# Transformer step with experts: earlier loads, reordered routing steps and no barrier ahead of the first expert

## What was changed

The router weights and their halves get memory of their own. They are loaded first on POOL's queue after two small steps at the kernel's start and split there by ScalarE and VectorE. `rawx` moves behind the buffers of the experts, so that it no longer shares memory with `ehTh` and `ehTl`; SP loads units 4 to 7 when the last residual is added and the retention states are stored. VectorE splits one unit (not two) ahead of the routing. The comparisons and the products with the softmax weights are made for all three tiles in one operation each; the subtraction for the softmax comes after the marks; softmax and the weights of units 1 to 3 come after the first ids. The ranks have a signal of their own, and the counts go to another bank with a second one. The barrier ahead of the pick is gone, with POOL's drain. TensorE's dummy matmuls are changed: three new ones behind the logits, five instead of eleven behind the counts, twenty new ones ahead of the first turn. The lines that touch only names are cut.

```diff
@@ sbuf
+            wr = sb("wr", [P, DK, 8])
+            wrh = sb("wrh", [P, DK, 8], f32r)
+            wrl = sb("wrl", [P, DK, 8], f32r)
...
-                    moe["rawx"] = sb("rawx", [P, ERING], f32, a)
                     moe["xtok"] = nw
...
                     moe["warm"] = sb("warm", [P, 1], f32, a)
+                    moe["rawx"] = sb("rawx", [P, ERING], f32, a)
@@ dve_moe
-                dve.wait_ge(wr_hi, 1)
-                v.tensor_tensor(moe["wrl"][:], moe["wr"][:], moe["wrh"][:].bitcast(f32), ALU.subtract).then_inc(wr_made, 1)
-                for n in range(2):
-                    expert_lo(dve, v, 0, n)
+                expert_lo(dve, v, 0, 0)
...
-                v.tensor_tensor(R[:, 1, :, 0:1], R[:, 2, :, 1:2], R[:, 2, :, 0:1], ALU.subtract).then_inc(route_made, 1)
                 link(v.tensor_copy(R[:, 3], moe["ix"][:]))
-                io = cst("iota")[:, 0:8]
-                for t in range(NT):
-                    for c2 in range(2):
-                        last = v.tensor_scalar(R[:, 6 + c2, t, :], io, R[:, 3, t, c2:c2 + 1], None, ALU.is_equal)
+                io = cst("iota")[:, 0:8].unsqueeze(1).to_broadcast([P, NT, 8])
+                for c2 in range(2):
+                    last = v.tensor_tensor(R[:, 6 + c2], io, R[:, 3, :, c2:c2 + 1].to_broadcast([P, NT, 8]), ALU.is_equal)
                 link(last)
                 v.tensor_tensor(R[:, 10], R[:, 6], R[:, 7], ALU.add).then_inc(route_made, 1)
-
-                dve.wait_ge(lg_exp, 1)
-                link(v.tensor_scalar(R[:, 4, :, 0:1], R[:, 1, :, 0:1], 1.0, None, ALU.add))
-                link(v.reciprocal(R[:, 5, :, 0:1], R[:, 4, :, 0:1]))
-                link(v.tensor_tensor(R[:, 5, :, 1:2], R[:, 5, :, 0:1], R[:, 1, :, 0:1], ALU.mult))
-                for t in range(NT):
-                    for c2 in range(2):
-                        last = v.tensor_scalar(R[:, 8 + c2, t, :], R[:, 6 + c2, t, :], R[:, 5, t, c2:c2 + 1], None, ALU.mult)
-                link(last)
-                v.tensor_tensor(moe["cmb"][:], R[:, 8], R[:, 9], ALU.add)
-                expert_lo(dve, v, 0, 2)
-                expert_lo(dve, v, 0, 3)
+                v.tensor_tensor(R[:, 1, :, 0:1], R[:, 2, :, 1:2], R[:, 2, :, 0:1], ALU.subtract).then_inc(route_made, 1)
 
                 dve.wait_ge(rank_psum, 1)
...
-                for cc in range(1 + CHUNKS_OVER):
-                    last = v.tensor_scalar(moe["posc"][:, :, 8 * cc:8 * cc + 8], R[:, 11], -1.0 - P * cc, None, ALU.add)
-                link(last)
-                barrier(pool_too=True)
+                link(v.tensor_scalar(moe["posc"][:, :, 0:8], R[:, 11], -1.0, None, ALU.add))
...
                 pick(0, 0)
-
+                list_ids(0)
                 for cc in range(1, 1 + CHUNKS_OVER):
-                    last = v.tensor_scalar(moe["over"][0:1, 8 * (cc - 1):8 * cc], psum[1][0:1, NT * 8:NT * 8 + 8],
+                    v.tensor_scalar(moe["posc"][:, :, 8 * cc:8 * cc + 8], R[:, 11], -1.0 - P * cc, None, ALU.add)
+                dve.wait_ge(rank_psum, 2)
+                for cc in range(1, 1 + CHUNKS_OVER):
+                    last = v.tensor_scalar(moe["over"][0:1, 8 * (cc - 1):8 * cc], psum[3][0:1, 0:8],
                                            float(P * cc), None, ALU.is_gt)
...
                 v.tensor_copy(moe["extra"][:], moe["sorted"][:]).then_inc(extra_listed, 1)
-                list_ids(0)
+                dve.wait_ge(lg_exp, 1)
+                link(v.tensor_scalar(R[:, 4, :, 0:1], R[:, 1, :, 0:1], 1.0, None, ALU.add))
+                link(v.reciprocal(R[:, 5, :, 0:1], R[:, 4, :, 0:1]))
+                link(v.tensor_tensor(R[:, 5, :, 1:2], R[:, 5, :, 0:1], R[:, 1, :, 0:1], ALU.mult))
+                for c2 in range(2):
+                    last = v.tensor_tensor(R[:, 8 + c2], R[:, 6 + c2], R[:, 5, :, c2:c2 + 1].to_broadcast([P, NT, 8]), ALU.mult)
+                link(last)
+                v.tensor_tensor(moe["cmb"][:], R[:, 8], R[:, 9], ALU.add)
+                for n in range(1, AHEAD):
+                    expert_lo(dve, v, 0, n)
@@ pe_moe
                 last.then_inc(lgT_psum, 1)
+                idle_work(3, 7)
...
-                idle_work(9, 6)
-                pe.wait_ge(route_made, 2)
+                idle_work(9, 7)
+                pe.wait_ge(route_made, 1)
                 one = moe["r"][:, 10]
...
+                last.then_inc(rank_psum, 1)
                 for t2 in range(NT):
-                    last = mm(psum[1][:, 8 * NT:8 * NT + 8], ones, one[:, t2, :], start=(t2 == 0), stop=(t2 == NT - 1))
+                    last = mm(psum[3][:, 0:8], ones, one[:, t2, :], start=(t2 == 0), stop=(t2 == NT - 1))
                 last.then_inc(rank_psum, 1)
-                idle_work(11, 6)
-                barrier(pool_too=True)
+                idle_work(5, 7)
...
                 pe.wait_ge(extra_listed, 1)
+                idle_work(20, 5)
                 turn(0)
                 idle_work(5, 5)
@@ sync
                     if n == 4:
-                        sp.wait_ge(pick_made, 1)
+                        sp.wait_ge(x1_made, 12)
+                        sp.wait_ge(state_stored, 32 * DEPTH)
                     expert_load(0, 0, n)
@@ gpsimd
+                g.dma_start(wr[:], w_router[0].rearrange("(k p) n -> p k n", p=P)).then_inc(wr_loaded, 16)
                 load_bias(0)
...
                         pool.wait_ge(rows_filled, 16)
-                        pool.wait_ge(x1_made, 12)
-                        g.dma_start(moe["wr"][:], w_router[0].rearrange("(k p) n -> p k n", p=P)).then_inc(wr_loaded, 16)
...
                         pool.wait_ge(o_stored, 16)
-                        g.drain().then_inc(pool_phase, 1)
                         g.memset(half[:, 1:2], -0.5).then_inc(o_made, 2)
@@ scalar
+                act.wait_ge(wr_loaded, 16)
+                s.activation(wrh[:], wr[:], ACT.Copy).then_inc(wr_hi, 1)
                 squares(0, mix[0], lambda t: (x_rest if t else x_loaded, 16))
...
-                        act.wait_ge(wr_loaded, 16)
-                        s.activation(moe["wrh"][:], moe["wr"][:], ACT.Copy).then_inc(wr_hi, 1)
...
-                        act.wait_ge(route_made, 1)
+                        act.wait_ge(route_made, 2)
...
-                        barrier(pool_too=True)
@@ vector
+                dve.wait_ge(wr_hi, 1)
+                v.tensor_tensor(wrl[:], wr[:], wrh[:].bitcast(f32), ALU.subtract).then_inc(wr_made, 1)
                 make_modrow(0)
```

More of the change, by code:

```diff
@@ L205, in hybrid_step @@
         dve_chain, pool_chain, act_chain = sem("dve_chain"), sem("pool_chain"), sem("act_chain")
-        pe_phase, act_phase, dve_phase, pool_phase = (sem(n) for n in ("pe_phase", "act_phase", "dve_phase", "pool_phase"))
+        pe_phase, act_phase, dve_phase = (sem(n) for n in ("pe_phase", "act_phase", "dve_phase"))
         ids_made, xtok_full, fetch_begun = sem("ids_made"), sem("xtok_full"), sem("fetch_begun")
@@ L507, in extra_items, with dve_moe @@
                 return ns.snap(count), ns.snap(cur, min_val=0, max_val=EXPERTS * (1 + CHUNKS_OVER) - 1)
-            def dve_moe(dve, v, link, barrier):
+            def dve_moe(dve, v, link):
                 R = moe["r"]
-                dve.wait_ge(wr_hi, 1)
-                v.tensor_tensor(moe["wrl"][:], moe["wr"][:], moe["wrh"][:].bitcast(f32), ALU.subtract).then_inc(wr_made, 1)
-                for n in range(2):
-                    expert_lo(dve, v, 0, n)
+                expert_lo(dve, v, 0, 0)
                 for t in range(NT):
@@ L726, in pe_dense, with pe_moe @@
                 down_block(5, DENSE - 2, DENSE - 1, 0, False, True)
-            def pe_moe(pe, mm, mm3, barrier, idle_work):
+            def pe_moe(pe, mm, mm3, idle_work):
                 tr = nc.tensor.transpose
@@ L733, in pe_moe @@
                 for k in range(DK):
-                    last = mm3(psum[0][0:8, 0:TOK], moe["wrh"][:, k, :], moe["wrl"][:, k, :],
+                    last = mm3(psum[0][0:8, 0:TOK], wrh[:, k, :], wrl[:, k, :],
                                moe["hTh"][:, k, :], moe["hTl"][:, k, :], k == 0, k == DK - 1)
                 last.then_inc(lgT_psum, 1)
+                idle_work(3, 7)
                 pe.wait_ge(lgT_made, 1)
@@ L746, in pe_moe @@
                     for t2 in range(t + 1):
-                        mm(psum[1][:, 8 * t:8 * t + 8], cst("upper") if t2 == t else ones, one[:, t2, :],
-                           start=(t2 == 0), stop=(t2 == t))
+                        last = mm(psum[1][:, 8 * t:8 * t + 8], cst("upper") if t2 == t else ones, one[:, t2, :],
+                                  start=(t2 == 0), stop=(t2 == t))
+                last.then_inc(rank_psum, 1)
                 for t2 in range(NT):
-                    last = mm(psum[1][:, 8 * NT:8 * NT + 8], ones, one[:, t2, :], start=(t2 == 0), stop=(t2 == NT - 1))
+                    last = mm(psum[3][:, 0:8], ones, one[:, t2, :], start=(t2 == 0), stop=(t2 == NT - 1))
                 last.then_inc(rank_psum, 1)
```

(9 more changed lines are left out.)

9 lines of the change are left out of this document (removed).

## The computation

```python
def moe_ffn(h, w_router, wg, wu, wd):
    B, T, D = h.shape
    x = h.reshape(B * T, D)
    logits = (x @ w_router).astype(jnp.float32)
    vals, idx = lax.top_k(logits, TOP_K)
    w = jax.nn.softmax(vals, axis=-1)
    combine = jnp.sum(jax.nn.one_hot(idx, N_EXPERTS, dtype=jnp.float32) * w[..., None], axis=1).astype(h.dtype)
    out = jnp.zeros_like(x)
    for e in range(N_EXPERTS):
        out = out + combine[:, e:e + 1] * swiglu(x, wg[e], wu[e], wd[e])
    return out.reshape(B, T, D)
```

## Where the time went without the edit

| | us |
|---|---|
| median of 3 runs | 1350.52 |
| lowest and highest | 1349.04 and 1351.15 |
| the profiled execution | 1354.63 |
| its span | 1352.7 |
| TensorE busy in the span | 1269.5 (94%) |
| VectorE, ScalarE, POOL busy | 828.9, 638.9, 204.4 |

### One profiled run, no edit

How to read it: one execution, slowest core, us unless ns; L and a number is a source line. 1 busy time by engine, 2 the same in 40 slices (tenths; PEclk the granted TensorE clock), 3 DMA queues, 4 the chain that set the end, 5 groups by cost and what they waited for, 6 DMA issues and landing times.

```text
span 1352.7 us, 18176 instructions
## 1 busy us (share of the span) xinstructions
PE 1269.5 (94%) x6643; PEld 1054.2 (78%) x6644; DVE 828.9 (61%) x943; ACT 638.9 (47%) x798; POOL 204.4 (15%) x304
## 2 busy tenths in 40 slices
PE   6899988998999999989998999769999999999998
PEld 3677765787999999979776677668888888887885
DVE  0633465664334243283446563759898899898888
ACT  1342334423232232234423441348788778777774
POOL 1221932102000000022192200300000000000020
PEclk9999999999999999989999899879999999999999
DMA  9665654758624335234544445289999999999994
GB/s 345 213 238 205 253 189 150 215 187 332 227 94 158 121 94 170 81 105 154 209 156 156 152 168 163 79 308 342 379 387 353 376 393 356 373 395 355 345 394 173
DMA packets 95194, 322.72 MB, mean 239 GB/s; under 512 B 7024, under 2 KB 35920, under 8 KB 84384
## 3 DMA queue, kind: packets, MB, share of 16 engines
q1 hardware_dynamic: 83328, 280.73, 56.0%
q0 software_dynamic: 11808, 41.21, 9.3%
HBM read 303.00 MB, written 18.91 MB: 238 GB/s over the span
## 4 chain that ended last, share of the span: by engine, by line
PE 82%; DVE 7%; DMA 5%; issue 3%; ACT 1%; POOL 1%; SPq 0%; DVEq 0%; ACTq 0%; POOLq 0%
PE bank L1751 17%; PE bank L1753 16%; PE bank L1752 16%; PE bank L707 6%; PE bank L690 4%; PE bank L692 4%; PE bank L691 4%; PE bank L1769 3%; DMA raw<-in_w_ada 2%; PE bank L1925 2%; PE bank L1936 2%; DVE wlo L1421 1%; PE bank L812 1%; DMA nw<-in_ffn_norm 1%; PE bank L1946 1%
## 5 line engine op out<-in xcount | busy, mean ns | idle before, releaser
L408 DVE TENSOR_TENSOR wlo<-rawx,whi 128x1408 fp32r<-128x1408 f32 (+2 forms) x126 | 173.2, 1410 | 20.6 <-ACT whi L403 20.4
L408 DVE TENSOR_TENSOR wlo<-raw,whi 128x1408 fp32r<-128x1408 f32 (+1 forms) x126 | 173.1, 1411 | 20.0 <-ACT whi L403 19.7
L403 ACT ACTIVATE whi<-raw 128x1408 fp32r<-128x1408 f32 (+1 forms) x126 | 149.6, 1211 | 48.4 <-PE bank L1753 46.0
L1751 PE MATMUL bank<-whi,xeh 128*128 128x512 f32 (+1 forms) x432 | 163.6, 379 | 2.4 <-DVE wlo L408 2.4
L1752 PE MATMUL bank<-wlo,xeh 128*128 128x512 f32 (+1 forms) x432 | 162.4, 376 | 0.0
L403 ACT ACTIVATE whi<-rawx 128x1408 fp32r<-128x1408 f32 (+2 forms) x126 | 147.1, 1213 | 32.1 <-PE bank L1753 30.6
L1753 PE MATMUL bank<-whi,xel 128*128 128x512 f32 (+1 forms) x432 | 161.8, 374 | 0.0
L1421 DVE TENSOR_TENSOR wlo<-raw,whi 128x2048 fp32r<-128x2048 f32 (+3 forms) x42 | 86.2, 2057 | 113.1 <-ACT whi L1205 113.0
L1205 ACT ACTIVATE whi<-raw 128x2048 fp32r<-128x2048 f32 (+3 forms) x42 | 72.3, 1721 | 140.5 <-DMA raw<-in_w_in 99.4
L1751 PE MATMUL bank<-whi,hTh 128*128 128x512 f32 (+2 forms) x336 | 125.8, 374 | 4.6 <-DVE wlo L1421 2.5
L1753 PE MATMUL bank<-whi,hTl 128*128 128x512 f32 (+2 forms) x336 | 123.5, 367 | 0.0
(11 more groups left out here) (316 smaller groups left out, 2393.7 us busy)
## 6 DMA issues: line engine op xcount, KB each, us to landing
raw<-in_w_ada SPq DMA_DIRECT2D x48, 1024.0 KB, 6.5
raw<-in_w_exp_gate SPq DMA_DIRECT2D x36, 704.0 KB, 6.7
raw<-in_w_exp_up SPq DMA_DIRECT2D x36, 704.0 KB, 6.4
rawx<-in_w_exp_gate SPq DMA_DIRECT2D x36, 704.0 KB, 6.5
rawx<-in_w_exp_up SPq DMA_DIRECT2D x36, 704.0 KB, 7.2
raw<-in_w_exp_down SPq DMA_DIRECT2D x18, 1024.0 KB, 8.4
rawx<-in_w_exp_down SPq DMA_DIRECT2D x18, 1024.0 KB, 7.6
raw<-in_w_in SPq DMA_DIRECT2D x16, 1024.0 KB, 5.1
```

The lines of the kernel that those rows point to most:

```text
L403: s.activation(expert_split(wflat[0], n), expert_raw(n), ACT.Copy).then_inc(unit_hi, 1)
L408: v.tensor_tensor(expert_split(wflat[1], n), expert_raw(n), expert_split(wflat[0], n).bitcast(f32), ALU.subtract).then_inc(unit_lo, 1)
L1751: mm(out, ah, bh, start=first, stop=False)
```

## A guess before measuring

TensorE was taken to bound the kernel from the first expert on, so that expert's start decides: -9.5 - 0.2 + 0.5 = -9.2 us, 1345.4 profiled, 4.1 lower for a median of 1341.3; range 1337.8 to 1345.2.

## Measured

Faster: a run takes 0.58% less time than it did.

| | before | changed |
|---|---|---|
| median of five runs each, us | 1350.60 | 1343.44 |
| lowest and highest | 1349.04 to 1351.49 | 1340.41 to 1344.32 |
| ratio of the medians, 95% interval | | 0.9942 (0.9928 to 0.9957) |
| the profiled execution | 1354.63 | 1343.99 |
| its span | 1352.7 | 1342.3 |

The changed kernel is faster by 7.2 us (0.6%).

The account below looks back on a forecast made before the run.

Parts of the forecast that it names:

- the 32 KB ahead of the bias rows: Kernel's start: router weights loaded first on POOL's queue, priced at 0.5 us within bounds of nothing and 1.6 us.
- The 0.2 us of the first unit: First expert unit: ran partly at the lower clock before, so a further gain of 0.2 us.
- The rule on turns: Stores of normed rows: engines alternate queues per packet, so loads delay stores some 4 us, to near 868; sum stays.
- Rival 4: Gather waits for the rows' stores, slowed by loads at 162 GB/s; experts at 895.3, slower, 1353.0; chance 0.05.
- the 40 passes: The 20 dummies ahead of the first turn: 3.6 us at the lower clock, then the upper, 6.7 us in all.
- rival 1: Clock holds in logits and dummies; experts start at 881.4, -11.6 us, 1338.9; chance 0.15.
- the upper-level bound: VectorE's copy of the logits: 865.6 if the upper clock holds throughout, against 867.2 with the same clock.
- The way in: Time from the norm's last residual to the first expert: 44.80 us before, forecast 35.3, 9.5 us earlier.
- The other weak step: End of the sum: the profiled 1345.4 us lowered by 4.1, the profile's distance from the median, to give 1341.3.
- The likeliest case: The forecast itself: first expert 9.5 us earlier, -9.2 us in all, median 1341.3; chance 0.52.

Follow-up runs that it names:

- second profile: The kernel before timed and profiled again without an edit; ratio to the other runs of before 1.0005.
- early loads alone: Kernel before with only the second half of the ring moved and units 4 to 7 loaded at the last residual; ratio to before 0.9987.
- early router weights alone: Kernel before with only the router weights loaded and split at the kernel's start; ratio to before 0.9986.
- late loads: Changed kernel with the loads of units 4 to 7 waiting for the pick again; ratio to before 0.9961.
- ranks late: Changed kernel with softmax and the weights of units 1 to 3 ahead of the ranks on VectorE again; ratio to before 0.9957.
- barrier with POOL: Changed kernel with the four-engine barrier ahead of the pick and POOL's drain put back; ratio to before 0.9955.
- barrier without POOL: Changed kernel with a barrier over TensorE, ScalarE and VectorE put back ahead of the pick; ratio to before 0.9951.
- no dummies: Changed kernel without the 20 dummy matmuls ahead of the first turn; ratio to before 0.9906.

## Afterwards

### Why the prediction was right in its time and wrong in two of its steps

**Where it held.** The logits start with the low half of the tokens (11.76 us after the residual, forecast 11.8). The gather takes 4.2 us, forecast 4.5. By the Trainium skill, "DMA: Bandwidth & Descriptors", section "Anatomy of one DMA — SWDGE (gpsimd) path", a fixed part of about 2.0 us and the bytes at 436 GB/s would give an estimate of 3.2 us. The runs do not agree with it, and they decide: with units 4 to 7 loaded early the gather took 4.1 to 4.7 us. The gather is hidden by the 20 dummies (by 0.6 us, not 2.5), the turn to the first expert takes 2.7 us (2.8), VectorE is through with unit 3 before its part of the turn (by 0.28 us, not 2), and TensorE has no new wait after that. The early loads are what made the gather short, and putting one of the three edits back into the changed kernel costs 6.3 us (loads), 5.8 (order on VectorE) or 5.4 (barrier with POOL's drain). These are 17.5 us together, more than the whole 13.8. For one thing, each of them, put back alone, also lets TensorE idle, and matmuls behind it run at the lower clock (1.1, 1.4 and 1.8 us of these costs). For another, the order and the barrier lie over each other: in the kernel before VectorE came late to the pick anyway, and the barrier kept it 1.06 us in one profile and not noticeably in three (second profile, early loads alone, early router weights alone), where the pick follows `posc` by 0.25 us. The barrier's price is thus one of the changed order, not of the kernel before.

**The start.** I took 0.5 us for the 32 KB ahead of the bias rows. The first row of the modulation came at 32.1 us on average in the three profiles with the old start and at 31.9 (31.3 to 32.9) in the eleven with the new one: no price. The 0.2 us of the first unit did not come either (459.5 us behind the first expert, 459.4 before).

**The rule on turns.** The stores of the rows took 10.7 us while the loads ran, and 8.6 in the changed kernel with late loads; the zero row behind them landed 20.1 us after the residual (17.7 with late loads). The prediction's rule from the Trainium skill, "DMA: Bandwidth & Descriptors", section "Queues, rings and completion order", turns between queues packet by packet, had it near 19.5. The lengthening agrees with it; no run shows the turns themselves. Rival 4 asked for loads, gate rows and stores at 162 GB/s; together they moved at 221 to 419 in the stretches from 854 to 870. From the landing to the gather's issue there were 3.6 us, not 6, as the gather was issued 1.8 us earlier than forecast and the stores landed some half a microsecond later.

**Where it failed: the clock.** The step is "The ranks' and counts' narrow matmuls and the waits before them make me expect the lower level at first", with 6.7 us for the 40 passes; they took 4.73, and rival 1, which has the clock hold, got a chance of 0.15. The same error stands at the logits, where I took 866.4 between two bounds and the upper-level bound (17.1 us after the residual) came out to 0.1 us. The way in came out 4.3 us shorter than forecast: 0.7 from logits to copy, 0.9 from ranks to list (ranks and counts 1.93, forecast 2.34, and the five dummies), 2.2 from the issue of the gather to the end of the dummies; the rest is 0.5 in small terms. So 3.8 of 4.3 lie where matmuls ran at 2.4 GHz and I had reckoned with 1.2 in part. The way in is even 1.9 us shorter than in rival 1: the list comes earlier by 1.0, and the rest is small, as the passes take 0.118 us, not 0.126, and the turn 2.7, not 2.8.

Why it held can be read in part from the kernels in which it did not. The rows on which I based the lower level, 864 to 866 and 892 to 894, stand after a wait for the router weights and after one for the gather. I took them as what narrow matmuls do. With the first of these waits gone (early router weights alone) the logits ran at 1.00; with it they fell to 0.50 or 0.52 in both profiles of before. TensorE's longest idle time from the logits to the first expert is now 1.14 us, and the clock stays at 1.00. Where an undone edit made TensorE wait 3.87 (ranks late), 3.00 (barrier with POOL) or 0.88 us (barrier without POOL) ahead of the list, and then the usual 1.15 ahead of the dummies, the 40 passes took 6.13, 6.54 and 6.36; with the 1.15 alone they took 4.73, in the changed kernel and in that with late loads. The Trainium skill, "TensorE: Matmul & The Clock Gate", section "What's actually happening", has it that the array is throttled unless activity releases it. The idle 5.65 us without the dummies, clock 0.50, agree.

Waits are not the whole of it. In the first profile of before the clock fell once more, behind the counts:

```profile
872.00:874.00 2.00, 2.00 (x15) 2.00 (x15) 1.97 (x8) 0.81 (x1) 0.00 (x0) 0.76 0.00 0
874.00:876.00 2.00, 2.00 (x11) 2.00 (x11) 2.00 (x3) 0.00 (x0) 0.00 (x0) 0.50 0.00 0
```

Ahead of that TensorE had idled 0.57 us for the copied logits and 0.40 for the marks, no longer than in the second profile of before and in the two kernels with one early load each, where the clock was 1.00 there. So "the full level from 868 on even among narrow matmuls", said for rival 1, misreads the trace, and the same order of work met both levels. In none of the seven profiles with the new order and no wait put back did the clock fall between logits and list. What made it fall in the one of before stays open, and no run varied the idle time by itself.

**From the profile to the median.** The other weak step is the last: I took the gain, counted on one execution, over to the median in full. The way in gained 13.8 us and the medians 7.2 and 11.0. In the table, the median gains less than the way in for every kernel, by 0.7 to 6.2 us. The part ahead of the way in explains that a single profile can be off: the last residual came anywhere from 842.0 to 852.0 us in the profiles of all these kernels, in which nothing differs up to there but the router's load, which had no price. It does not explain why medians lie on one side. Both profiles of before were long executions (1354.63 at a median of 1350.6, 1357.4 at 1351.68), so their way in may be longer than that of a usual one. The medians point the same way. Among the other kernels timed on one chip they lie as far apart as their ways in, to within 2.1 us and to either side: late loads against no dummies 5.8 and 5.2 us, barrier with POOL against the changed kernel 5.4 and 5.4, early router weights against the changed kernel 9.1 and 9.9. Only to the kernel before is the distance smaller each time. Executions without a profile have no trace, so this stays open. It also follows that 1341.3 lay near the measured 1343.44 and 1341.36 by the help of two errors of opposite sign, 4.3 us too little on the way in and some too much in the median. That is luck. The likeliest case was right in its order of events and its bound, not in the level of the clock.

### What to carry to other kernels

Count the gain of closing a gap ahead of TensorE twice: the wait itself, and what runs behind it at the lower clock (a 1.7 us wait for router weights cost 3.2 us to the next copy). Before a small transfer on the critical path, look at which loads are triggered in the same microsecond; moving them to where the DMA engines have room was worth 6.3 us here, and dummies that lasted about as long as the transfer kept the clock at no cost. Where a gain is a per cent, take its size from marks inside the trace, counted from an event that the change doesn't touch, and its worth from medians, and expect the two to differ.

### What the runs showed of the hardware

- A drain on POOL took 3.0 us after the last store had landed, in a barrier or without one (863.45 to 866.48, 866.9 to 869.91); without it POOL went on 0.1 us after the landing.
- The same 40 passes of 128 columns took 4.73 us where TensorE had idled 1.15 us ahead of them, and 6.1 to 6.5 us where it had idled 0.88 to 3.87 us more ahead of the list. In the kernel before the same 22 passes took 4.02 us in one profile and 2.70 in another, with the same idle times of 0.57 and 0.4 us ahead.
- A gather of 512 KB took 4.1 to 4.7 us where no load was issued in the 3 us ahead of it, and 9.2 to 9.8 us where four loads of 704 KB were issued in the 1.8 us ahead of it and more behind it.
